# A decoder layer on eight cores: FFN1's first chunks woven into the modulation, the keys' rotation on VectorE, scores and GLU ahead of the retention state

## The chip, the cores and the metric

The kernel runs on the 8 cores of one Trainium2 chip. The cores don't talk to each other: each computes its own share of the tokens. The time is that of the slowest core, in microseconds (us) of device time, from one launch. Lower is better.

## The reference, cut to what matters

One layer of a decoder (D = 1024, 512 prompt tokens, 8 sampled sequences of 4 tokens) in float32:

```python
mod = silu(c) @ w_ada + b_ada                       # 9 vectors of 1024: shift, scale, gate of three parts
x += 0.5 * g1 * swiglu(rms(x) * (1 + sc1) + sh1)    # FFN1: 1024 -> 2 x 2816 -> 1024
u, q, k, v, g = split((rms(x) * (1 + sc2) + sh2) @ w_in_mix)
y = gelu(s5_scan(u)); a, b = split(y @ s5_w_glu); s5_out = a * sigmoid(b)
S = sum over the past of rotary(k) * decay x v      # retention state
o = scores(q, k) v + (q * decay) S
x += g2 * ([s5_out, silu(g) * head_norm(o)] @ w_out_mix)
x += 0.5 * g3 * swiglu(rms(x) * (1 + sc3) + sh3)    # FFN2
y = rms(x) * (1 + scf) + shf
```

It returns y, the last states of the S5 scan and the retention states.

## The kernel before, in words

**Work by core.** Each core owns 80 tokens (72 of the prompt and 8 for sampled sequences), and recomputes FFN1 and the projections u, k, v for the other 432 tokens of the prompt behind its own, so that no state need be passed. FFN1 so runs on 512 tokens, FFN2 on the 80 own ones.

**Precision.** A float32 product is made of three single-pass ones: a weight chunk is split into a high part (copied by ScalarE, `split_hi`, L526) and a low part (the difference, VectorE, `split_lo`, L994), the activations likewise (`hl`), and TensorE adds high x high, high x low and low x high. Small matmuls run in plain float32, which is two records each in the trace.

**Chunks.** Weights come in chunks of up to 1 MiB (128 x 2048), in an order written out by hand, through SyncE's (SP's) one DMA queue (`load_chunk`, L376 to L388). A chunk's load waits until its buffer's last chunk is used. FFN1 goes in two halves j of 11 up chunks and 8 down chunks. An up chunk gives two sums of 512 tokens (`unit`, L1343 to L1357: 16 matmuls with the high part at L1351, 8 with the low at L1356, each twice). ScalarE takes Silu of the one (L626), VectorE multiplies the other to it (`h`, L1018), and both split the result into `hid` (L526, L1022). ScalarE's `split_hi` of the next chunk stands in its queue behind the `hid` copy of this one.

**Modulation.** Of the 88 tiles of 128 modulation values the 16 of the first norm's shift and scale are made by TensorE, from eight 1 MiB loads `ada_pe`: four blocks of 512 columns, with the 2 vectors of c as stationary operand (`mod_block`, L1384), copied as 2 rows of PSUM, and transposed back (L1396). The other 72 are products on VectorE with a broadcast row of c (`c_row`, `ada_product`, L797, 144 of them, four to a 1 MiB load `ada`), spread over FFN1 by `ada_share`, up to five a chunk.

**Start.** ScalarE squares x (L543), VectorE adds the squares (L823), TensorE sums over partitions (L1329), ScalarE and VectorE make the factor, TensorE spreads it (L1336), VectorE scales all tiles (L858) and, once all 16 modulation tiles are there, hi (L566) and lo (L863) parts are made tile by tile. `first_pair` (L1362 to L1376) takes chunk 0 as they come.

**Mixer.** u and k are projected, the S5 sums over the past are made between k's matmuls, then q and v (L1509, L1570). VectorE turns the inputs (`turn_inputs`, L1119 to L1126), scans (L1172) and rotates back (L1181 to L1186). GpSimd rotates the keys (`rotate_k`, L503 to L508) meanwhile. Then on TensorE: y (L1604), g's projection, k's transposes (L1613), S (L1619), the scores (L1625), the two GLU chunks (L1634), o (L1643), the new state (L1653), and the output projection in four parts (`out_part`, L1656). VectorE makes the product of the GLU's halves (L1229) and the head norm (from L1233). ScalarE's Sigmoid (L739) stands behind `split_late(0)`, the high part of FFN2's first chunk.

**FFN2.** Chunks rotate through ten buffers; `split_late(n)` splits them, `late_chunk` (L1719, L1722) multiplies. A pair of chunks gives 256 hidden columns, whose product (L1310) is transposed by TensorE (L1708) behind the next pair.

## Time and profile before

| | us |
|---|---|
| median of 3 runs (683.83 to 686.55) | 685.75 |
| the profiled execution | 686.09 |
| its span on the slowest core (core 5) | 684.1 |
| spans of all cores | 671.8 to 684.1 |
| TensorE busy | 637.2 (93%) |
| VectorE busy | 530.5 (78%) |
| ScalarE busy | 249.4 (36%) |
| GpSimd busy | 227.6 (33%) |

Times in the rows below are from the start of the span of core 5; 2.0 us of the profiled execution lie around the span. In rows, PE is TensorE (PEld its weight loads), DVE VectorE, ACT ScalarE, POOL GpSimd, and L a line of the kernel. A timeline row gives start, duration, engine, line, operation, output<-input, the count of instructions merged into it, and in brackets the idle time ahead of it and what ended it. Durations of merged rows are of the whole row. The mean duration of a matmul contains its way through the array, so a group's busy time over its count, not that mean, is the pace.

### The profile page before, as it was taken

To read this page: it belongs to the slowest core of one execution; us is meant where nothing else is said; L and a number is where in the kernel's file an instruction comes from. 1 tells how busy PE (TensorE), PEld (TensorE's weight loads), DVE (VectorE), ACT (ScalarE), POOL (GpSimd) and SP (SyncE) were. 2 spreads that over 40 slices of the span, in tenths; PEclk is the share of its full clock that TensorE was granted. 3 is DMA by queue.
4 is the path that set the end of the run, shared out by engine and by line. 5 is a ranking of instruction groups with operands and counts; after the bars stand their busy time and mean duration, and the time that the engine had idled before them with its cause. 6 is when DMAs were issued, how large, how long until landed. Compare 5 with 4: busy or idle time off the path is not lost.

```text
span 684.1 us, 9042 instructions; the slowest of 8 cores (671.8 to 684.1 us)
## 1 busy us (share of the span) xinstructions
PE 637.2 (93%) x3514; PEld 483.5 (71%) x3514; DVE 530.5 (78%) x767; ACT 249.4 (36%) x312; POOL 227.6 (33%) x302
## 2 busy tenths in 40 slices
PE   4799999999999899999999899999978948899995
PEld 0137888888887688888888689887856947566663
DVE  0348989999689899999996666567699247999883
ACT  1346234313211122221321445672221153677752
POOL 0000003999999999970000000250196000000000
PEclk9899999999999999999999999999999979999997
DMA  8995686889456666573854123322633697699950
GB/s 259 333 329 175 189 243 181 208 233 291 153 192 201 215 243 237 197 253 137 295 192 162 43 85 104 123 68 96 229 132 122 211 322 275 206 315 349 339 236 20
DMA packets 20634, 140.09 MB, mean 205 GB/s; under 512 B 2544, under 2 KB 2800, under 8 KB 5488
## 3 DMA queue, kind: packets, MB, share of 16 engines
q1 hardware_dynamic: 20592, 139.52, 62.0%
q8 instruction: 28, 0.46, 0.3%
q14 instruction: 14, 0.11, 0.1%
HBM read 138.61 MB, written 0.90 MB: 204 GB/s over the span
## 4 chain that ended last, share of the span: by engine, by line
PE 70%; DVE 14%; DMA 9%; issue 3%; ACT 2%; SPq 1%; DVEq 0%; ACTq 0%
PE acc L1351 26%; PE acc L1356 13%; PE acc L1719 5%; PE acc L1509 5%; DVE pn L797 4%; DMA late<-in_ada_pe 3%; PE pn L1719 3%; DMA raw<-in_down 3%; PE acc L1722 3%; PE acc L1389 2%; DMA late_eighth<-in_up 2%; PE pn L1509 2%; PE acc L1570 2%; PE acc L1454 2%; DVE wlo L994 1%
## 5 line engine op out<-in xcount | busy, mean ns | idle before, releaser
L797 DVE SCALAR_TENSOR_TENSOR pn<-ada,c_row 128x1024 f32<-128x1024 f32 x144 | 182.9, 1270 | 3.2
L1351 PE MATMUL acc<-hl,whi 128*128 128x512 f32 x672 | 164.2, 396 | 0.0
L1351 PEld LDWEIGHTS acc<-hl,whi 128*128 128x128 f32 x672 | 126.6, 188 | 30.9
L526 ACT ACTIVATE whi<-raw 128x2048 fp32r<-128x2048 f32 (+2 forms) x46 | 77.3, 1682 | 57.2 <-DMA raw<-in_down 40.3
L994 DVE TENSOR_TENSOR wlo<-raw,whi 128x2048 fp32r<-128x2048 f32 (+2 forms) x41 | 84.3, 2055 | 12.2 <-ACT whi L526 9.8
L1356 PE MATMUL acc<-hl,wlo 128*128 128x512 f32 x336 | 85.5, 396 | 0.0
L1351 PE MATMUL acc<-hid,whi 128*128 128x512 f32 x308 | 76.2, 403 | 2.1 <-ACT whi L526 2.1
L1356 PEld LDWEIGHTS acc<-hl,wlo 128*128 128x128 f32 x336 | 63.3, 188 | 15.4
L1351 PEld LDWEIGHTS acc<-hid,whi 128*128 128x128 f32 x308 | 59.0, 192 | 17.3 <-ACT whi L526 3.0
L526 ACT ACTIVATE hid<-h 128x512 fp32r<-128x512 f32 x22 | 13.9, 633 | 149.4 <-DVE h L1018 149.4
L487 POOL TENSOR_TENSOR hl<-h,hl 128x256 fp32r<-128x256 f32 (+1 forms) x16 | 12.6, 788 | 139.3 <-ACT hl L526 139.1
L1509 PE MATMUL acc<-whi,hl 128*128 128x512 f32 x128 | 40.6, 398 | 5.7 <-DVE prod L1122 4.1
L1356 PE MATMUL acc<-hid,wlo 128*128 128x512 f32 x154 | 40.2, 411 | 0.0
L472 POOL MEMSET epsm<- 128x4 f32 x1 | 0.1, 102 | 113.0 <-ACT s5pow L636 113.0
L1356 PEld LDWEIGHTS acc<-hid,wlo 128*128 128x128 f32 x154 | 29.9, 196 | 7.1
L1509 PEld LDWEIGHTS acc<-whi,hl 128*128 128x128 f32 x128 | 23.7, 188 | 12.1 <-issue 4.3
L543 ACT ACTIVATE tmp<-x 128x504 f32<-128x504 f32 x14 | 8.7, 622 | 54.6 <-DVEq L1042 33.4
L468 POOL TENSOR_TENSOR et<-u_o,k_o 128x4 f32<-128x4 f32 (+6 forms) x28 | 24.1, 861 | 2.2
L1018 DVE TENSOR_TENSOR h<-tmp,acc 128x512 f32<-128x512 f32 x22 | 15.1, 687 | 12.4 <-PE acc L1356 8.1
L466 POOL TENSOR_TENSOR q_o<-et,s5pow 128x4 f32<-128x4 f32 (+6 forms) x28 | 24.2, 866 | 0.0
L1389 PE MATMUL acc<-ada_pe,prm 128*2 128x512 f32 x32 | 16.2, 670 | 8.6 <-DMA ada_pe<-in_ada_pe 8.6
L469 POOL TENSOR_TENSOR et<-q_o,swp 128x4 f32<-128x4 f32 (+6 forms) x28 | 22.5, 802 | 0.0
(365 smaller groups left out, 1060.1 us busy)
## 6 DMA issues: line engine op xcount, KB each, us to landing
ada<-in_ada SPq DMA_DIRECT2D x36, 1024.0 KB, 6.6
raw<-in_up SPq DMA_DIRECT2D x28, 1024.0 KB, 8.7
raw<-in_down SPq DMA_DIRECT2D x16, 704.0 KB, 7.4
late<-in_up SPq DMA_DIRECT2D x9, 1024.0 KB, 16.0
raw<-in_proj SPq DMA_DIRECT2D x8, 1024.0 KB, 5.3
ada_pe<-in_ada_pe SPq DMA_DIRECT2D x4, 1024.0 KB, 11.7
late<-in_ada_pe SPq DMA_DIRECT2D x4, 1024.0 KB, 27.1
more<-in_up SPq DMA_DIRECT2D x4, 1024.0 KB, 14.2
```

What stands on the lines that cost most here:

```text
L466: st.mark(tt(ri, er, qi, ALU.mult))
L468: st.mark(tt(et[:, 0, s, n:2 * n], rr, ii, ALU.subtract))
L469: st.step(tt(et[:, 1, s, n:2 * n], ri, ir, ALU.add))
L526: return fn(out, in_, ACT.Copy, scale=scale)
L797: ins = stt(out=junk, in0=ada[i % 2][:, k], scalar=1.0, in1=c_row[:, c], op0=ALU.mult, op1=ALU.mult, accum_out=mod[:, ADA_DVE[2 * i + k], ...
L994: tt(low(c)[:, at:n], buffer(c)[:, at:n], high(c)[:, at:n].bitcast(F32), ALU.subtract).then_inc(lo_ready, 1)
L1351: mm(bank(n), w_of(whi[c % HI], t), rhs[:, t, part], start=(t == 0 and part == 0), stop=False)
L1356: ins = mm(bank(n), w_of(low(c), t), rhs[:, t, 0], start=False, stop=(t == tiles - 1))
L1389: ins = mm(acc[i // 2][0:NC_, i % 2], cs[:, k], ada_pe[slot][:, 512 * (k % 4):512 * (k % 4 + 1)], start=(k == 0), stop=(k == DT - 1))
L1509: ins = mm(to, hl[:, k, part, P * t:P * (t + 1)], w, start=(k == 0 and n == 0), stop=(k == DT - 1 and n == 2))
L1719: mm(to[0:OS], x_hl[:, part], whi_late[n % 4][:, at:at + 512], start=first and part == 0, stop=False)
L1722: ins = mm(to[0:OS], x_hl[:, 0], low(c)[:, at:at + 512], start=False, stop=last)
```

## The change

**Start.** The 16 modulation tiles come as eight loads, each with shift and scale of one tile t (256 columns). `mod_tile(t)` multiplies them with c padded to 32 columns, four k's into four 32-partition strips of PSUM, ScalarE copies the 128 x 256 result, and `turn_mod` sums the strips and transposes with a small matrix `pick`. VectorE norms and modulates tile by tile, and TensorE takes chunks 0 and 1 of FFN1 over each tile as it comes. The squares have a buffer each and are summed by TensorE over tiles too; x comes in two halves ahead of all weights, and its first 8 tokens are copied rather than loaded. Chunk 3 gets a place of its own (7), so loads of chunks 4 to 6 are one ahead; lc is loaded later, once chunk 3 is used. In FFN1's first iteration VectorE's ada products stand ahead of chunk 2's low part.

**Mixer.** The keys' rotation goes to VectorE: tile 0 ahead of its wait for y, tiles 1 to 3 behind q's decay. `turn_inputs(2)` goes ahead of the low part of v's first chunk, and ScalarE's `split_hi(PV)` ahead of its copies of k. TensorE has the scores and the GLU ahead of S, and `out_part(0, 0)` ahead of o. The Sigmoid stands ahead of `split_late(0)` and has a buffer (u_o) that is free earlier; VectorE's product of the GLU ahead of its addition to S. SP's wait for ssm_ready moves behind the loads up to FFN2's chunk 3. VectorE's splits of late chunks 0 to 3 stand one place later each.

SyncE: the order of the first loads, and of the later ones:

```diff
             sp.dma_start(prm[:], a["prm"]).then_inc(prm_in, 16)
-            for i in range(4):
+            for s in range(2):
+                t = slice(DT // 2 * s, DT // 2 * (s + 1))
+                sp.dma_start(x[:, t], a["x"].rearrange("p (t n) -> p t n", t=DT)[:, t]).then_inc(x_in[s], 16)
+            load_ada_pe(0)
+            load_chunk(0)
+            load_ada_pe(1)
+            load_ada_pe(2)
+            load_chunk(1)
+            for i in range(3, DT):
                 load_ada_pe(i)
-            sp.dma_start(x[:], a["x"].rearrange("p (t n) -> p t n", t=DT)).then_inc(x_in, 16)
-            sp.dma_start(x_g[:], a["x_g"].rearrange("p (t n) -> p t n", t=DT)).then_inc(x_in, 16)
-            for i in range(4, 2 * ADA_BLOCKS):
-                load_ada_pe(i)
-            load_chunk(0)
-            load_chunk(1)
+            load_chunk(2)
             sp.dma_start(c_row[:], a["c"].rearrange("p (c k) -> p c k", c=NC_)).then_inc(c_in, 16)
-            load_chunk(2)
-            sp.dma_start(lc[:], a["s5_c"].rearrange("p (t r c) -> p t r c", t=NT, r=2)).then_inc(lc_in, 16)
+            load_chunk(RAW)
...
+                if c < 2 * RAW:
+                    load_chunk(c + 1)
                 load_ada_until(before.stop)
-                load_chunk(c)
+                if c > 2 * RAW:
+                    load_chunk(c)
                 load_ada_until(after.stop)
                 if c == DOWN[0]:
                     sp.dma_start(cst[:], a["cst"]).then_inc(cst_in, 16)
+                    sp.wait_ge(*used(RAW))
+                    sp.dma_start(lc[:], a["s5_c"].rearrange("p (t r c) -> p t r c", t=NT, r=2)).then_inc(lc_in, 16)
                     sp.dma_start(b_raw[:], a["s5_b"].rearrange("p (r t c) -> p r t c", r=2, t=NT)).then_inc(bb_in, 16)
...
-            sp.wait_ge(ssm_ready, 1)
-            sp.dma_start(a["ssm"], ssm_out[:].rearrange("p r t w -> p (r t w)")).then_inc(stored, 16)
             for c in range(OUT + 1, CHUNKS):
+                if c == UP2 + 4:
+                    sp.wait_ge(ssm_ready, 1)
+                    sp.dma_start(a["ssm"], ssm_out[:].rearrange("p r t w -> p (r t w)")).then_inc(stored, 16)
```

The keys' rotation of one tile, now on VectorE (GpSimd's `rotate_k`, L495 to L513, goes):

```diff
+                cos, sin = (cstv(n)[:, HEADS * HD * t:HEADS * HD * (t + 1)].rearrange("p (h d) -> p h d", h=HEADS)
+                            for n in ("rk_cos", "rk_sin"))
+                st.mark(tt(kr_tmp[:, 0], k[:, :, 0], cos, ALU.mult))
+                st.mark(tt(kr_tmp[:, 1], k[:, :, 1], sin, ALU.mult))
+                st.mark(tt(kr_tmp[:, 2], k[:, :, 0], sin, ALU.mult))
+                st.step(tt(kr_tmp[:, 3], k[:, :, 1], cos, ALU.mult))
+                st.mark(tt(k[:, :, 0], kr_tmp[:, 0], kr_tmp[:, 1], ALU.subtract))
+                st.step(tt(k[:, :, 1], kr_tmp[:, 2], kr_tmp[:, 3], ALU.add))
```

ScalarE: start, and mixer:

```diff
-            act.wait_ge(x_in, 32)
+            fn(rms[:, 0:1], eps_t[:], ACT.Sqrt)
             for m in range(DT):
                 square(0, m)
...
-                copy(mod_rows[:, 512 * i:512 * (i + 1)], acc[i // 2][0:NC_, i % 2]).then_inc(mod_rows_act, 1)
+            act.wait_ge(sq_used, DT)
+            fn(rms[:, 0:2], acc[0][:, :, 0], ACT.Sqrt, bias=eps_t[:])
+            fn(rms[:, 2:4], acc[1][:, :, 0], ACT.Sqrt, bias=eps_t[:]).then_inc(root_ready, 1)
+
+            def read_mod_rows(t):
+
+                act.wait_ge(mod_rows_done, t + 1)
+                if t >= 2:
+                    act.wait_ge(mod_turn_done, t - 1)
+                copy(mod_rows[t % 2], mod_out[t % 2]).then_inc(mod_rows_read, 1)
+            read_mod_rows(0)
+            split_hi(0)
+            hi_tile(0)
+            read_mod_rows(1)
+            hi_tile(1)
             read_mod_rows(2)
-            split_hi(0)
+            hi_tile(2)
+            split_hi(1)
             read_mod_rows(3)
-            act.wait_ge(shift_ready, 1)
-            hi_tile(0)
-            hi_group(0)
-            for t in range(1, DT):
+            read_mod_rows(4)
+            for t in range(3, DT - 2):
                 hi_tile(t)
-            split_hi(1)
+                read_mod_rows(t + 2)
+            hi_tile(DT - 2)
+            hi_tile(DT - 1)
             act.wait_ge(c_in, 16)
             fn(c_row[:], c_row[:], ACT.Silu).then_inc(c_ready, 1)
+            split_hi(2)
...
 
+            split_hi(PV)
...
             split_late(0)
-            act.wait_ge(late_done, 1)
-            act.wait_ge(s_done, 1)
-            fn(sig[:], own4(own_a), ACT.Sigmoid).then_inc(sig_ready, 1)
             split_late(1)
             split_late(2)
-            fn(rms[:, 0:1], eps_t[:], ACT.Sqrt)
```

VectorE: start and the first chunks:

```diff
+            def norm_tile(t):
+                st.mark(stt(out=xr[:, t], in0=x[:, t], scalar=prmv("gain")[:, t:t + 1], in1=pn0, op0=ALU.mult, op1=ALU.mult))
...
+            def modulate_tile(t):
+
+                dve.wait_ge(mod_turn_done, t + 1)
+                sh, sc = mod[:, SH1 + t], mod[:, SC1 + t]
+                st.mark(v.tensor_scalar(sh, mod_turned[:, 0], prmv("bias")[:, SH1 + t:SH1 + t + 1], None, ALU.add))
+                v.tensor_scalar(sc, mod_turned[:, 1], prmv("bias")[:, SC1 + t:SC1 + t + 1], 1.0, ALU.add, ALU.add).then_inc(mod_turn_read, 1)
+                dve.wait_ge(mod_turn_read, t + 1)
+                st.wait()
+                st.mark(v.tensor_scalar(nt[t % 2][:, 0:GB], xr[:, t, 0:GB], sc[:, 1:2], sh[:, 1:2], ALU.mult, ALU.add))
+                v.tensor_scalar(nt[t % 2][:, GB:TOK], xr[:, t, GB:TOK], sc[:, 0:1], sh[:, 0:1], ALU.mult, ALU.add).then_inc(nt_ready, 1)
 
             def lo_tile(t):
                 dve.wait_ge(h_hi_ready, t + 1)
-                stt(out=hl[:, t, 1, GB:TOK], in0=nt[:, t, GB:TOK], scalar=mod[:, SH1 + t, 0:1], in1=hl[:, t, 0, GB:TOK].bitcast(F32),
-                    op0=ALU.add, op1=ALU.subtract).then_inc(h_lo_ready, 1)
+                dve.wait_ge(nt_ready, t + 1)
+                st.wait()
+                tt(hl[:, t, 1], nt[t % 2][:], hl[:, t, 0].bitcast(F32), ALU.subtract).then_inc(h_lo_ready, 1)
...
+            norm_tile(0)
+            for t in range(DT):
+                modulate_tile(t)
+                if t == 1:
+                    split_lo(0)
+                if t < DT - 1:
+                    norm_tile(t + 1)
+                lo_tile(t)
+                if t == 4:
+                    split_lo(1)
...
-                    split_lo(UP[j] + f + 1)
                     before, after = ada_share(j, f)
+                    if (j, f) == (0, 0):
+                        ada_products(before)
+                        split_lo(2)
+                        before = range(0)
+                    elif (j, f) != (0, 1):
+                        split_lo(UP[j] + f + 1)
                     ada_products(before)
```

VectorE: the mixer and the late splits:

```diff
             c_mul(v_in, v_in, enter[:, 0], enter[:, 1], c8)
+            turn_inputs(2)
             split_lo(PV)
-            turn_inputs(2)
...
+            rotate_k(0)
             dve.wait_ge(y_done, 1)
...
+            for t in range(1, 4):
+                rotate_k(t)
+            dve.sem_inc(rope_done, 1)
+            dve.wait_ge(sc_done, 1)
...
+            st.mark(v.tensor_copy(ssm_out[:, :, :, 0:2], z[:, :, :, NS - 1:NS + GB:GB]))
+            v.tensor_copy(ssm_out[:, :, :, 2], z[:, :, :, OS - 1]).then_inc(ssm_ready, 1)
...
+            dve.wait_ge(sig_ready, 1)
+            dve.wait_ge(late_done, 2)
+            tt(mix[:, 0:CT], sig[:], own4(own_b), ALU.mult).then_inc(mixed, 1)
             dve.wait_ge(s_done, 1)
             dve.wait_ge(s0_in, 16)
             tt(s0[:, 0], s0[:, 0], tok[2], ALU.add).then_inc(s_ready, 1)
...
-            split_late(0)
...
             residual(G2, tok[0:2], ((out_done, 1), (late_done, 4)), summed=False)
-            split_late(1)
+            split_late(0)
             residual(G2, (own_a, tok[3]), ((out_done, 2), (late_done, 6)))
...
             own_norm(0, SC3, SH3, nf, 2, split_normed)
+            split_late(1)
             split_late(2)
-            split_late(3)
...
             dve.sem_inc(snew_ready, 1)
+            split_late(3)
```

TensorE: start:

```diff
+            for m in range(DT):
+                pe.wait_ge(sq_ready, m + 1)
+                for c in range(4):
+                    ins = mm(tok[c][:, 0:1], xr[:, m, P * c:P * (c + 1)], prmv("mean")[:, 0:1], start=(m == 0), stop=(m == DT - 1))
+                ins.then_inc(sq_used, 1)
...
+            def mod_tile(t):
+
+                pe.wait_ge(ada_pe_in[t], 16)
+                if t >= 2:
+                    pe.wait_ge(mod_rows_read, t - 1)
+                for k in range(DT):
+                    q = k % 4
+                    ins = mm(mod_out[t % 2][32 * q:32 * q + 32], c_pad[:, k], ada_pe[t][:, k], start=(k < 4), stop=(k >= 4))
+                ins.then_inc(mod_rows_done, 1)
+
+            def turn_mod(t):
+                pe.wait_ge(mod_rows_read, t + 1)
+                if t:
+                    pe.wait_ge(mod_turn_read, t)
+                for w in range(2):
+                    ins = mm(mod_turned[:, w], mod_rows[t % 2][:, P * w:P * (w + 1)], prmv("pick"), start=True, stop=True)
+                ins.then_inc(mod_turn_done, 1)
+
+            def early_hi(c, t):
+
+                if t == 0:
+                    pe.wait_ge(hi_ready, c + 1)
+                for part, tiles in enumerate((h_hi_ready, h_lo_ready)):
+                    pe.wait_ge(tiles, t + 1)
+                    for s in range(2):
+                        mm(bank(2 * c + s), up_w(s)(whi[c], t), hl[:, t, part], start=(t == 0 and part == 0), stop=False)
+
+            def early_lo(c, s, t):
+                if t == 0 and s == 0:
+                    pe.wait_ge(lo_ready, c + 1)
+                ins = mm(bank(2 * c + s), up_w(s)(low(c), t), hl[:, t, 0], start=False, stop=(t == DT - 1))
+                if t == DT - 1:
+                    ins.then_inc(acc_ready, 1)
+
+            def early_lo_pair(t):
+                for s in range(2):
+                    early_lo(0, s, t)
+
+            mod_tile(0)
+            spread_factor(1, range(4))
+            turn_mod(0)
+            for _ in range(3):
+                mm(own_b, ident, x[:, 0], start=True, stop=True)
+            early_hi(0, 0)
+            mod_tile(1)
+            turn_mod(1)
+            mod_tile(2)
+            early_hi(0, 1)
+            turn_mod(2)
+            early_lo_pair(0)
+            early_lo_pair(1)
+            early_hi(0, 2)
+            early_lo_pair(2)
+            early_hi(1, 0)
+            mod_tile(3)
+            early_hi(1, 1)
+            turn_mod(3)
+            early_hi(1, 2)
+            mod_tile(4)
+            turn_mod(4)
+            for t in range(3, DT - 1):
+                early_hi(0, t)
+                early_hi(1, t)
+                if t < DT - 2:
+                    mod_tile(t + 2)
+                early_lo_pair(t)
+                if t < DT - 2:
+                    turn_mod(t + 2)
+            early_hi(0, DT - 1)
+            early_lo_pair(DT - 1)
+            early_hi(1, DT - 1)
...
+                    early_lo(1, s, t)
...
-                    if j == 0 and f == 0:
-                        first_pair()
+                    if j == 0 and f < 2:
```

TensorE: mixer:

```diff
-            pe.wait_ge(rope_done, 1)
...
-            ins.then_inc(s_done, 1)
-
             pe.wait_ge(qd_ready, 2)
             for h in range(HEADS):
...
                 ins.then_inc(late_done, 1)
...
+            pe.wait_ge(rope_done, 1)
+            for h in range(HEADS):
...
+            ins.then_inc(s_done, 1)
+
+            out_part(0, 0)
...
-            out_part(0, 0)
```

## Rows read from the trace of the kernel before

**Rows 1.** The cores: span and mean granted TensorE clock.

```profile
core 5: 684.1 us, clock 0.971
```

**Rows 2.** The chain of waits, in order of time: start, duration, what.

```profile
62.69 3.75 PE acc L1351 x16
...
118.92 3.74 PE acc L1351 x16
...
534.86 16.40 DMA late_eighth<-in_up
```

**Rows 3.** The timeline of the start.

```profile
8.60 16.17 PE L1389 MATMUL acc<-ada_pe,prm 128*2 128x512 f32 x32 [8.60 <-DMA ada_pe<-in_ada_pe]
...
36.65 1.05 PE L1329 MATMUL pn<-prm,h 128*128 128x1 f32 x8
...
40.95 1.91 ACT L526 ACTIVATE whi<-raw 128x2048 fp32r<-128x2048 f32 x1 [0.81 <-DMA raw<-in_up]
...
55.31 1.28 ACT L598 ACT_TABLE_LOAD   x1
```

**Rows 4.** Groups of TensorE's instructions by line and form: busy us, mean ns.

```profile
L1570 PE MATMUL acc<-nf,raw 128*64 128x80 f32 x128 | 4.6, 233 | 0.0
...
L1604 PE MATMUL pn<-z,lc 128*32 128x80 f32 x64 | 1.6, 237 | 1.3 <-DVEq L1187 1.3
```

**Rows 5.** The timeline of VectorE and ScalarE in FFN1's first chunks.

```profile
68.65 2.28 DVE L994 TENSOR_TENSOR wlo<-raw,whi 128x2048 fp32r<-128x2048 f32 x1
...
74.82 0.69 DVE L1018 TENSOR_TENSOR h<-tmp,acc 128x512 f32<-128x512 f32 x1
...
78.67 2.28 DVE L994 TENSOR_TENSOR wlo<-raw,whi 128x2048 fp32r<-128x2048 f32 x1
...
100.98 0.17 DVE L893 TENSOR_SCALAR s5t<-s5t 128x16 f32<-128x16 f32 x1
...
108.70 0.69 DVE L1018 TENSOR_TENSOR h<-tmp,acc 128x512 f32<-128x512 f32 x1
...
113.32 1.91 ACT L526 ACTIVATE whi<-raw 128x2048 fp32r<-128x2048 f32 x1
```

**Rows 6.** Windows of 3 us: PE, PEld, DVE, ACT, POOL, granted clock, DMA share, GB/s.

```profile
27.00:30.00 3.00, 1.43 (x2) 0.21 (x3) 1.98 (x3) 2.00 (x7) 0.00 (x0) 0.50 1.00 341
```

**Rows 7.** The timeline of the mixer.

```profile
503.13 0.73 PE L1509 MATMUL acc<-whi,hl 128*128 128x512 f32 x2 [1.90 <-DVE prod L1122]
...
505.52 6.41 DVE L1172 TENSOR_TENSOR_SCAN z<-a_tab,zero,z 128x1280 f32<-128x1280 f32 x2
...
514.54 1.35 DVE L1181 TENSOR_TENSOR rot<-z,et 128x640 f32<-128x640 f32 x1
514.76 0.70 PE L1509 MATMUL acc<-whi,hl 128*128 128x512 f32 x2 [1.60 <-DVE more_lo L994]
...
524.77 0.81 DVE L1183 TENSOR_TENSOR rot<-z,et 128x640 f32<-128x640 f32 x1
...
526.09 0.80 PE L1604 MATMUL pn<-z,lc 128*32 128x80 f32 x32
...
529.52 0.48 DVE L1197 TENSOR_TENSOR y_o<-u_o,prm 128x320 f32<-128x320 f32 x1
...
533.46 0.63 PE L1613 MATMUL acc<-prm,k_o 128*80 128x128 f32 x4
...
545.44 1.95 PE L1653 MATMUL pn<-vt,ko 80*128 80x128 f32 x16
...
555.83 0.88 DVE L1233 BATCH_NORM_STATS2 stat<-acc 80x6 f32<-80x128 f32 x4
...
555.97 0.80 PE L1570 MATMUL acc<-mix,more 128*64 128x80 f32 x8 [8.57 <-DVE mix L1229]
...
567.13 1.88 PE L1570 MATMUL acc<-mix,late 128*64 128x80 f32 x48 [1.54 <-issue]
```

**Rows 8.** The timeline of FFN2's start.

```profile
588.59 0.36 PE L1708 MATMUL acc<-prm,res_rows 80*128 80x80 f32 x2 [2.02 <-DVE res_rows L1310]
```

239 lines of the change are left out of this document (81 added, 158 removed).

## The prediction

> **What bounds the kernel now.** I read the cores first: core 5 is the slowest [rows 1], and the sum is made on it. Then the chain of waits in order of time. TensorE carries it nearly everywhere: from 62.69 on, a chunk of FFN1's up projection takes (118.92 - 62.69) / 5 = 11.25 us without a wait [rows 2]. So a microsecond taken ahead of FFN1 comes off the end, if the other engines keep step. The chain leaves TensorE where the change works: before the first FFN1 matmul, and late, where a chunk of FFN2 is 16.40 us on its way [rows 2].
>
> **Start: arrivals.** Weights stream without a pause. The first ada_pe MiB is there at 8.60, after 1.28 MiB in all; chunk 0 is split on arrival at 40.95, after 11.31 [rows 3]: 3.23 us per MiB. In the new order the last ada_pe tile comes after 12.28 MiB, c_row after 14.28, the first ada chunk after 16.28: at 44.1, 50.6 and 57.0. The dropped x_g transfer (32 KB) and lc's later place I cost at nothing: chunks there are loaded two ahead. Uncovered, lc's 0.5 MiB would cost 1.6.
>
> **Start: the modulation's matmuls.** Total columns stay: 32 matmuls of 512 before, 64 of 256 now, each of two records. A 512-column record takes 0.43 at full clock (16.17 us for 32, the first six at half speed) [rows 3], so a new tile of 16 records takes 3.4 us one after another. But they go to four 32-column strips. The nearest rows are y's product, 25 ns for an 80-column record in such strips, and 36 ns in 64-column ones [rows 4]; one after another it would be 67. So I take 0.37 of 3.4 = 1.3 us, between 0.85 (four at once) and 3.4; two at once give 1.9. y's strips begin at 526.09 right behind full-width matmuls, with no gap [rows 7]. The Trainium skill (TensorEngine Tiling (Array Packing), Key Properties) says that a change of tiling mode drains TensorE, and each of the eight tiles makes two. By it the start would be longer by 16 drains; by the trace each is too short to see.
>
> **Start: the chain.** Squares are now summed by TensorE, four matmuls a tile, and four take 1.05 [rows 3]. x's first half lands at 8.5, and ScalarE has squared a tile by 9.2. Eight tiles are 8.4, and 2 more while the clock is low: 19.5. Factor, first tile, spread, norm, modulation, hi and lo part: first FFN1 matmul about 24.5. Then each tile is a round trip: lo part 0.75, two matmuls 0.5, four for chunk 1 0.95, the modulation tile two ahead 1.3, ScalarE's copy of its rows 0.4 and of the hi part 0.6 (scaled from 1.91 for 2,048 columns [rows 5]): 4.5. ScalarE's order makes it one: hi of tile t+1 stands behind the rows of t+2. Earlier, VectorE's first weight split (2.2) stands ahead of lo of tile 1. I get hi of tile 3 at 42.5, of tile 6 at 56.0, of tile 7 at 58.2. TensorE then needs 6.4: chunk 1 ends at 64.6, not at 62.69 + 11.25 = 73.9. That would be 9.3.
>
> **What VectorE leaves of it.** c_row's Silu stands behind hi of tile 7: a table load of 1.28 and 1.9 [rows 3, 5], so 61.4, and the first ada product waits for it. From there VectorE is the bound for some chunks. One costs it 10.0 us, split to split, of which split, three products and h are 6.8 [rows 5]; ScalarE splits the next chunk behind h (2.5 with its copy). Chunk 3 can start at 61.4 + 10.0 + 4.6 + 2.5 = 78.5, where TensorE is ready at 75.8. Chunk 4's h starts after 10.0 + 7.8 (no split) + 10.0 + 10.0 + 2.0 (a dozen steps of 0.17 [rows 5]) + 6.2 = 46.0, and chunk 6's split ends 6.5 behind that, as now (108.70 to 115.23 [rows 5]): 113.9. Chunk 6 starts at 118.92 now [rows 2]. Gain 5.0; after it VectorE's 10.0 fits under 11.25. Bounds: 9.4 if ada's landing at 57.0 is the limit; 0.8 with 1.9 a tile (seven on the path); 5.0 - 14.7 = -9.7 with 3.4. For a spell at low clock I take off 1.0: behind a pause it is 0.50 at 27 to 30 [rows 6]. **4.0.**
>
> **Mixer.** v's projection loses two waits, 1.90 and 1.60 [rows 7]: turn_inputs(2) goes ahead of the split, and GpSimd no longer works beside VectorE, whose 128x640 products take 1.35 with it and 0.81 alone [rows 7]. ScalarE's split ahead of k's copies costs 0.9, half of itself. q's projection, which needs k's first copies, then ends at 498.3 and v's follows at once: 96 matmuls at 11.25 / 48 = 0.234 are 22.5, so 520.8, where it ends at 526.09 now. VectorE has turned the inputs by 500.1; from there the scans (6.4 [rows 7]), the split (2.3) and the S5 rotation (12 x 0.84 = 10.1) reach 518.9. So y doesn't wait. It takes 1.6 and g's projection 4.7: 527.1, where the transposes begin at 533.46 now [rows 7].
>
> rotate_k on VectorE is 6 operations of 256 columns a tile: 320 take 0.48 [rows 7], so 2.3 a tile, at most 2.9, at least 1.9. The first hides behind y's matmuls to within 0.6. The others end at 532.8, while TensorE has transposes, scores and GLU until 532.9; at 2.9 it waits 2. The work from 533.46 to 545.44 stays, 12.0 [rows 7], with out's first quarter, 2.2, in it: 541.3. From the statistics to the end of out 13.2 go by (555.83 to 569.01 [rows 7]): 554.5. **14.5.** Most is the gap: TensorE idles 8.57 until 555.97 [rows 7], as the Sigmoid stands behind ScalarE's split_late(0), and that behind the chunk issued at 534.86 [rows 2]. Now the Sigmoid is first, and SP's wait for ssm_ready moves behind seven loads, which start at 521; out's 3 MiB take 9.7 and are there by 531.
>
> **FFN2.** VectorE's late splits move back by one place, so one more (2.28) stands ahead of the product for which TensorE already waits 2.02 [rows 8]: **-2.2**, at best 0.
>
> **Sum.** 4.0 + 14.5 - 2.2 = 16.3 off the profiled execution's 686.1: 669.8. The median of the runs is 0.35 lower: 669.5.
>
> **Rivals.** (a) The modulation tiles run two at once, or the drains count: start 0.8 - 1.0, total 12: 673.6; at one after another -10.7, total 1.6: 684. For it: a matmul's two records lie in one strip and must follow one another; against: y's have four in a row in one strip, and still come every 25 ns [rows 4]. 0.20, of it 0.04 for the far end. (b) The start is bound by arrivals: +9.4, no clock spell: 664. For it: four at once; against: ScalarE's round trip. 0.15. (c) The gap is not removed but handed over: rope_done late on a slow VectorE (2) and out's chunks late, or another core, where the gap is shorter, becomes the slowest. Only half of the 14.5: 677. 0.12. (d) The change doesn't do what it says: ScalarE and VectorE fall so far behind that FFN1 from chunk 3 on runs no earlier than now, and only the mixer gains: 686.1 - 12.3 = 673.8. For it: 4.3 of the start's 9.3 are lost so already. Its time is that of (a), and it is counted there. (e) Slower: the interleaved start runs at half clock. Its 35 us of TensorE work from 20 on become 70, of which the pauses take 9: chunk 1 ends at 90.6, 16.7 later than now, total 16.7 - 12.3 = 4.4 slower: 690. It decides from 12.3 us lost, half of that work at half clock. For it: the 0.50 behind pauses [rows 6]; against: it lasts some 6 us there. 0.04.
>
> **Numbers.** The forecast has 0.49, (a) to (e) the rest. The range leaves out most of (e) and the far end of (a): 661 to 680. Over 0.5% (3.4 us, about what a measurement can tell from no change) faster: the forecast, (b), (a) but for its far end and (c) but for 0.01: 0.49 + 0.15 + 0.16 + 0.11 = 0.91. Within it: those two, 0.05. Slower: (e), 0.04.
>
> **What would show it.** Right: first FFN1 matmul near 24.5, chunk 1's end near 64.6, a wait of some 3 us of TensorE for ScalarE's split ahead of chunk 3 and a shorter one ahead of chunk 6; the Sigmoid before any late split, no gap over 3 us between GLU and out; S right behind GLU; a longer wait at FFN2's first transposition. Wrong: a modulation tile over 2 us, a clock of 0.50 over much of 20 to 60, TensorE waiting for rope_done or for out's weights.

## The result, and the profile after

The median of 8 runs is 683.62 us (681.02 to 684.59), where the kernel before has 685.75 in 8 runs beside it. The ratio is 0.9964, with a 95% interval of 0.9946 to 0.9982: some 2 us faster, where 16 were forecast, and above the range of 661 to 680. The profiled execution took 684.19, its slowest core is now core 7:

```profile
core 0: 670.6 us, clock 0.983
core 7: 682.4 us, clock 0.977
```

Four of the experiments below (e9 to e12) ran while some cores of the chip were held back, and have no ratio; their traces are read on the cores that were not, or ahead of it.

Cores are again up to 12 us apart, so the table has means over all eight of the start times in their timelines (us). The three columns with "to" are stretches.

| | FFN1's first matmul | chunk 1 ends | first down chunk | u's second chunk | u's second chunk to y | y to FFN2 | FFN2 to last transposition | last transposition |
|---|---|---|---|---|---|---|---|---|
| before | 48.8 | 72.9 | 174.1 | 439.6 | 82.9 | 47.3 | 99.7 | 669.5 |
| after | 30.4 | 74.8 | 182.8 | 446.7 | 77.3 | 42.9 | 101.7 | 668.7 |

(Chunk 1's end of before is chunk 0's, 61.7, and the 11.25 of [rows 2]. u's second chunk is the second chunk of weights in u's projection. What is called the last transposition, here and in the expectations, is TensorE's last row, the sum for the last norm behind the last transposition.) So the start is 1.9 later, not 9.3 earlier, FFN1 loses another 6.8 up to its first down chunk, the mixer gives back 5.6 and 4.4, and FFN2 takes 2.0.

**The start** of the changed kernel, TensorE's timeline on core 7 (start, duration, line, output<-input, count, and in brackets the idle time before):

```profile
9.63 13.78 PE L1392 MATMUL acc<-prm,et 128*128 128x1 f32 x64 [9.63 <-ACT et L537]
23.34 1.93 PE L1403 MATMUL acc<-ada_pe,c_pad 128*32 128x256 f32 x16
...
26.12 0.85 PE L1411 MATMUL pn<-prm,tmp 128*128 128x2 f32 x4
26.83 3.94 PE L1438 MATMUL acc<-x,prm 128*128 128x512 f32 x6
30.21 1.49 PE L1421 MATMUL acc<-hl,whi 128*128 128x512 f32 x4
31.63 1.07 PE L1403 MATMUL acc<-ada_pe,c_pad 128*32 128x256 f32 x16
...
38.71 1.22 PE L1421 MATMUL acc<-hl,whi 128*128 128x512 f32 x2 [1.98 <-DVE hl L881]
39.73 0.85 PE L1411 MATMUL pn<-prm,tmp 128*128 128x2 f32 x4
...
48.70 0.50 PE L1411 MATMUL pn<-prm,tmp 128*128 128x2 f32 x4
...
54.60 1.07 PE L1403 MATMUL acc<-ada_pe,c_pad 128*32 128x256 f32 x16
...
59.02 1.07 PE L1403 MATMUL acc<-ada_pe,c_pad 128*32 128x256 f32 x16
...
75.08 3.91 PE L1377 MATMUL acc<-hl,whi 128*128 128x512 f32 x16
```

The squares' 64 records take 13.78, 0.215 each, not 0.13. Then the same 16 records of a modulation tile are 1.93 long at 23.34 and 1.07 at 31.63. FFN1's first matmul stands at 30.21. VectorE then makes TensorE wait until 38.71 (1.98 here, 2.1 to 2.3 on the other cores), and everything is slow up to about 46: the turn of 4 records takes 0.85 at 39.73 and 0.50 at 48.70. Only from 54.60 on is a tile 4.42 (59.02 - 54.60). The windows of the same core show the granted clock (the number ahead of the DMA share):

```profile
24.00:27.00 3.00, 3.00 (x21) 1.99 (x14) 0.71 (x2) 1.66 (x2) 0.00 (x0) 1.00 0.95 314
...
36.00:39.00 3.00, 1.02 (x3) 0.29 (x2) 2.52 (x3) 0.00 (x0) 0.00 (x0) 0.50 1.01 350
39.00:42.00 3.00, 3.00 (x10) 2.39 (x9) 1.35 (x5) 0.23 (x1) 0.00 (x0) 0.50 1.03 350
...
45.00:48.00 3.00, 3.00 (x23) 1.71 (x23) 0.00 (x0) 0.20 (x1) 0.00 (x0) 0.81 0.95 303
```

From 36.0 to 46.1 it is 0.50, the lower level, 1.2 GHz. So it fell 0.7 before the long wait began, behind two shorter ones of TensorE for ScalarE (0.50 and 0.87), and the long wait isn't its only cause. Core 5 is alike; on the other six cores the clock fell at 37.1 to 41.2, during the long wait or behind it, and was low for 3.4 to 6.9. The mean of the eight is 6.8. At 24 to 27 the column says 1.00, yet the turn at 26.12 takes the 0.85 that it takes at 39.73 under 0.50: read durations there, not the column.

**FFN1.** VectorE's, TensorE's and SP's timelines on core 7:

```profile
71.89 1.23 DVE L803 SCALAR_TENSOR_TENSOR pn<-ada,c_row 128x1024 f32<-128x1024 f32 x1 [2.60 <-ACT c_row L605]
96.94 1.23 DVE L803 SCALAR_TENSOR_TENSOR pn<-ada,c_row 128x1024 f32<-128x1024 f32 x1 [2.37 <-DMA ada<-in_ada]
```

```profile
89.11 5.54 PE L1377 MATMUL acc<-hl,whi 128*128 128x512 f32 x16 [2.63 <-ACT whi L520]
...
126.95 5.53 PE L1377 MATMUL acc<-hl,whi 128*128 128x512 f32 x16 [2.35 <-ACT whi L520]
```

```profile
86.51 0.33 SPq L394 DMA_DIRECT2D raw<-in_up  x1
86.89 0.43 SPq L366 DMA_DIRECT2D ada<-in_ada  x1
87.36 0.43 SPq L394 DMA_DIRECT2D raw<-in_up  x1
```

The first ada product starts at 71.89, 3.2 ahead of chunk 1's end. TensorE waits 2.63 ahead of chunk 3 on every core, and on five (1, 2, 5, 6, 7) 2.35 to 2.65 ahead of chunk 6. Behind the first wait 16 records take 5.5 on six cores, behind the second on three (1, 5, 7), where they otherwise take 3.9; on cores 2 and 6 they take 4.0 both times. The five are the cores on which VectorE waits 2.0 to 3.1 for ada's fourth chunk. It was asked for at 86.89, between two chunks of weights, once SP's wait for the end of chunk 2 was over, and landed 10 us later (9.6 to 10.6 on the five cores, 7.2 to 7.8 on the other three).

**Mixer.** TensorE on core 7:

```profile
527.56 1.39 PE L1661 MATMUL pn<-z,lc 128*32 128x80 f32 x64
...
534.59 0.63 PE L1627 MATMUL acc<-y_o,raw 128*64 128x80 f32 x10
538.36 3.38 PE L1627 MATMUL acc<-y_o,raw 128*64 128x80 f32 x53 [3.14 <-issue]
...
545.92 2.72 PE L1701 MATMUL acc<-vt,kt 128*128 128x128 f32 x22 [0.59 <-issue]
...
557.99 0.67 PE L1729 MATMUL acc<-prm,on 80*128 80x80 f32 x4 [2.40 <-DVE on L1269]
```

v's projection has no wait. From y's start to the transposes it is 5.9, where [rows 7] have 7.4, and the gap ahead of out is gone: only 2.40 is left, for the head norm. New is a pause in the middle of GLU's first chunk, whose inputs were there for 10 records already. The profile puts it on nothing ("issue"), and behind it the clock of this core is at 0.50 once more:

```profile
536.00:538.00 2.00, 0.00 (x0) 0.00 (x0) 1.93 (x6) 0.00 (x0) 0.00 (x0) 0.92 1.03 262
538.00:540.00 2.00, 1.64 (x24) 1.65 (x26) 1.85 (x5) 0.00 (x0) 0.00 (x0) 0.50 0.96 295
```

All eight cores stop in GLU or ahead of S: 0.8 to 3.1 in one pause. In **FFN2** the wait of [rows 8] has become three, and the three together are 3.8 instead of 2.0:

```profile
578.84 1.15 PE L1780 MATMUL acc<-late_lo,nf_hl 128*80 128x512 f32 x4 [0.88 <-DVE late_lo L1248]
...
586.12 1.16 PE L1780 MATMUL acc<-wlo,nf_hl 128*80 128x512 f32 x4 [1.51 <-DVE wlo L1248]
588.65 0.36 PE L1766 MATMUL acc<-prm,res_rows 80*128 80x80 f32 x2 [1.38 <-DVE res_rows L1336]
```

### The profile page after: what moved, and what is told of

Same layout as the page of the kernel before. It is cut to its first block, busy times and chain, and to the rows that moved or that the text cites. A ratio compares the mean times of both kernels' runs of the same rounds, so it can differ in the third digit from the quotient of the medians.

```text
span 682.4 us, 9370 instructions; the slowest of 8 cores (670.0 to 682.4 us)
## 1 busy us (share of the span) xinstructions
PE 639.3 (94%) x3656; PEld 499.6 (73%) x3656; DVE 532.4 (78%) x809; ACT 248.5 (36%) x311; POOL 204.9 (30%) x278
## 4 chain that ended last, share of the span: by engine, by line
PE 71%; DVE 14%; DMA 8%; issue 4%; ACT 3%; SPq 0%; POOLq 0%; DVEq 0%; POOL 0%; ACTq 0%
PE acc L1377 21%; PE acc L1382 10%; PE acc L1566 8%; PE acc L1777 5%; DVE pn L803 5%; DMA raw<-in_down 5%; PE acc L1627 3%; PE pn L1777 3%; PE acc L1780 3%; DVE wlo L989 3%; PE acc L1421 2%; PE acc L1392 2%; PE acc L1511 2%; DMA ada<-in_ada 1%; ACT whi L520 1%
## 5 line engine op out<-in xcount | busy, mean ns | idle before, releaser
L1377 PE MATMUL acc<-hl,whi 128*128 128x512 f32 x640 | 159.7, 402 | 5.0 <-ACT whi L520 5.0
L1377 PEld LDWEIGHTS acc<-hl,whi 128*128 128x128 f32 x640 | 122.6, 192 | 35.9 <-ACT whi L520 5.9
L520 ACT ACTIVATE whi<-raw 128x2048 fp32r<-128x2048 f32 (+2 forms) x45 | 75.3, 1676 | 55.9 <-DMA raw<-in_down 40.9
L989 DVE TENSOR_TENSOR wlo<-raw,whi 128x2048 fp32r<-128x2048 f32 (+2 forms) x40 | 81.8, 2045 | 11.4 <-ACT whi L520 10.8
L1382 PE MATMUL acc<-hl,wlo 128*128 128x512 f32 x304 | 77.4, 396 | 0.0
L1377 PE MATMUL acc<-hid,whi 128*128 128x512 f32 x308 | 74.5, 397 | 1.5 <-ACT whi L520 1.5
L1382 PEld LDWEIGHTS acc<-hl,wlo 128*128 128x128 f32 x304 | 57.3, 188 | 14.0
L482 POOL TENSOR_TENSOR et<-u_o,k_o 128x4 f32<-128x4 f32 (+6 forms) x28 | 29.0, 1037 | 2.2
L478 POOL TENSOR_TENSOR u_o<-et,s5pow 128x4 f32<-128x4 f32 (+6 forms) x28 | 27.4, 978 | 2.3 <-POOL s5pow L469 0.2
L1421 PE MATMUL acc<-hl,whi 128*128 128x512 f32 x64 | 21.6, 461 | 3.4 <-DVE hl L881 2.5
L1392 PE MATMUL acc<-prm,et 128*128 128x1 f32 x64 | 13.8, 352 | 9.6 <-ACT et L537 9.6
```

Source lines behind the costliest of these rows:

```text
L478: st.mark(tt(rr, er, qr, ALU.mult))
L482: st.mark(tt(et[:, 0, s, n:2 * n], rr, ii, ALU.subtract))
L520: return fn(out, in_, ACT.Copy, scale=scale)
L989: tt(low(c)[:, at:n], buffer(c)[:, at:n], high(c)[:, at:n].bitcast(F32), ALU.subtract).then_inc(lo_ready, 1)
L1377: mm(bank(n), w_of(whi[c % HI], t), rhs[:, t, part], start=(t == 0 and part == 0), stop=False)
L1382: ins = mm(bank(n), w_of(low(c), t), rhs[:, t, 0], start=False, stop=(t == tiles - 1))
```

## The experiments

Ratios are to the kernel before, measured beside each run, with 95% intervals; the changed kernel has 0.9964. One per cent is 6.8 us.

### The two parts alone

`e1_start` has only the start, `e2_mixer` only the mixer and FFN2; each takes its lines of the diff and no others.

> Only the start of the change (squares summed on TensorE, modulation per tile, chunks 0 and 1 interleaved, the new order of loads), with the old mixer and the old places of FFN2's splits. Theory 1 (the start loses time): in the trace of the changed kernel the first down chunk of FFN1 begins 5.8 to 11.1 us later than before, core against core, and before's down phase gives little back: 7 to 10 us slower than before, 693 to 696 us, first down chunk at 180 to 185. Rival (the start is neutral, the mixer simply gained little): 684 to 688 us.

> Only the mixer's and FFN2's part of the change, with the old start. Theory 1: the mixer's 9 to 10 us (from the first matmul of u's projection to the first of FFN2: 136.3 us on average of the cores before, 126.3 after) come off, less 1 us in FFN2: 675 to 678 us. Rival (the mixer's gain comes only because its cores arrive late, or is handed over): 682 to 686 us.

Start alone: 1.0087 (1.0053 to 1.0121), 6 us slower, just under the 7 to 10 expected; first down chunk at 182.7 on average, as in the changed kernel. Mixer alone: 0.9801 (0.9774 to 0.9828), 13.6 us faster, where some 8 to 11 were expected, and close to the 12.3 of the prediction. So the start lost what the mixer won. But 6.0 - 13.6 is -7.6, and together they give -2.5: 5 us are missing, give or take some 3 by the three intervals. The traces agree: the mean span of the cores is 677.5 before, 4.6 more with the start, 11.9 less with the mixer and 2.0 less with both, so 5.3 are missing there. Some 3 of them lie between y and FFN2, where the mixer's part brings the mean from 47.3 to 40.9 with the old start, and from 46.1 to 42.9 with the new one. Some 2 lie between the first down chunk and u.

### What the start loses on TensorE

`e3_order`, its TensorE part (ScalarE splits chunk 1 ahead of tile 2, VectorE chunk 0 behind tile 1's lo part):

```diff
             turn_mod(0)
-            for _ in range(3):
-                mm(own_b, ident, x[:, 0], start=True, stop=True)
-            early_hi(0, 0)
             mod_tile(1)
             turn_mod(1)
+            early_hi(0, 0)
             mod_tile(2)
             early_hi(0, 1)
             turn_mod(2)
             early_lo_pair(0)
             early_lo_pair(1)
+            early_hi(1, 0)
             early_hi(0, 2)
             early_lo_pair(2)
-            early_hi(1, 0)
```

`e4_pairs`, VectorE and TensorE:

```diff
+            for m in range(0, DT, 2):
+                dve.wait_ge(sq_ready, m + 2)
+                tt(xr[:, m], xr[:, m], xr[:, m + 1], ALU.add).then_inc(pair_ready, 1)
...
-            for m in range(DT):
-                pe.wait_ge(sq_ready, m + 1)
+            for m in range(0, DT, 2):
+                pe.wait_ge(pair_ready, m // 2 + 1)
```

`e5_both` is both.

> The changed kernel with another order of the start: the second modulation tile stands in the place of the three idle matmuls and its rows are turned ahead of chunk 0's first matmuls, chunk 0's split stands behind the lo part of tile 1 on VectorE, and chunk 1's split and first matmul ahead of tile 2. The computation is whole. Theory 2 (a pause of 2 to 3 us at 36, and the clock at 0.50 from 36 to 47 behind it, cost half of what the start misses): no clock of 0.50 in the start, chunk 1 ends at 65 to 68 instead of 75.1, first ada product at 62 to 65 instead of 71.9, and as VectorE moves along with TensorE the whole of it reaches the end: 674 to 677 us. Rival A (VectorE, not TensorE, bounds FFN1 and hangs on the landing of ada's chunks): chunk 1 ends earlier, but chunk 6 does not, 681 to 684. Rival B (the new start holds a low clock wherever it is put): chunk 1 at 72 or later, 681 to 684.

> The changed kernel, with VectorE adding the squares of two tiles before TensorE sums them: 16 matmuls of one column instead of 32. The computation is whole. Theory 3 (the loads of 128x128 weights, 0.19 us each, two for each matmul, bound the squares: 13.8 us where I had taken 8.4): the squares end at 17.2 to 18 instead of 23.4, all behind them moves by 5 to 6, total 677 to 680 us. Rival (something else is late next: the arrival of the modulation's weights, or the pause of TensorE grows by as much): 681 to 684 us.

> Both of the start's edits together: VectorE adds squares in pairs, and the order of e3 (no idle matmuls, second modulation tile early, chunk 0's split behind the lo part). Theory: the two losses lie one behind the other on TensorE (squares until 23.4, pause and low clock from 36 on), so they add: against the changed kernel, e3 gave 7.3 and e4 6.4 at chunk 1's end on average of the cores; both give 12 to 14, chunk 1 ends at 61 to 63, total 1.3 to 1.6 per cent under e3's and e4's ratios minus what the first down chunk already lost to stalls: ratio to before 0.972 to 0.978. Rival (the arrival of the modulation's weights, 3.2 us for each MiB, takes over): chunk 1 ends at 64 to 66, ratio 0.980 to 0.984.

| | ratio | first FFN1 matmul | chunk 1 ends | first down chunk |
|---|---|---|---|---|
| after | 0.9964 | 30.4 | 74.8 | 182.8 |
| e3 | 0.9864 (0.9835 to 0.9893) | 29.7 | 67.5 | 175.5 |
| e4 | 0.9865 (0.9829 to 0.9901) | 24.4 | 68.4 | 175.8 |
| e5 | 0.9740 (0.9713 to 0.9767) | 24.7 | 62.2 | 169.8 |

Each gives 6.8 us of time, both together 15.3, give or take some 2.5: the losses stand one behind the other. The times of all three came out as expected or a little better. In e3 the long pause is gone on all cores, and the clock of 0.50 on six of them; on cores 4 and 7 it still holds for 3.3 from about 30 on, behind a wait for ScalarE of 1.2 and 1.5 that is 0.5 on the others. Core 5 shows no 0.50 (windows), though now the second tile and chunk 0's first matmuls run at the length of the low level (timeline). e3 moves several things at once, so the pause and the low clock around it are not priced apart.

```profile
36.00:39.00 3.00, 2.92 (x18) 1.58 (x21) 1.39 (x3) 0.63 (x1) 0.00 (x0) 1.00 1.01 336
```

```profile
26.18 1.93 PE L1403 MATMUL acc<-ada_pe,c_pad 128*32 128x256 f32 x16
...
29.49 2.05 PE L1421 MATMUL acc<-hl,whi 128*128 128x512 f32 x4
...
33.34 1.20 PE L1421 MATMUL acc<-hl,whi 128*128 128x512 f32 x4
```

In e4 the pace of the squares stays, and only their number halves (core 4): the cost is that of a record, not of an arrival. ScalarE's rows in the changed kernel say the same: its last squares are there at 14.7, and TensorE works on them until 23.4.

```profile
10.81 6.97 PE L1396 MATMUL acc<-prm,et 128*128 128x1 f32 x32 [10.81 <-DVE et L981]
```

```profile
12.55 2.19 ACT L537 ACTIVATE et<-x 128x512 f32<-128x512 f32 x4 [1.50 <-DMA x<-in_x]
```

What makes a record dear shows in the weight loads of one line, in the changed kernel and in the one before (durations least, median and greatest in ns, first and last start):

```profile
L1392 PEld LDWEIGHTS acc<-prm,et x64: 287/333/333, 9.6 to 23.0; 128*128 128x128 f32 x64
```

```profile
L1329 PEld LDWEIGHTS pn<-prm,h x16: 186/192/193, 36.6 to 441.6; 128*128 128x128 f32 x16
```

The same load of 128x128 weights takes 333 here and 192 there, 1.7 times as long, like the modulation tile (1.93 to 1.07) and the turn (0.85 to 0.50). The expectation of e4, that such loads cost 0.19 each and two a matmul, was right in its total by chance and wrong in its reason: the squares run wholly at the low level. The Trainium skill (TensorE: Matmul & The Clock Gate, What's actually happening) says that "the default state is throttled, and activity releases the throttle". The durations agree with the default; they stayed long until about 30, though TensorE was busy without a gap from 9.63 on.

### What VectorE and SP make of it

`e6_load6` asks for chunk 6 ahead of chunk 4. `e7_crow` makes c_row's Silu ahead of the last modulated rows and two ada products between VectorE's last tiles. `e8_best` has both, e5's edits, and c_row and ada's first chunk loaded ahead of chunks 2 and 3.

```diff
-                if c < 2 * RAW:
+                if c == RAW:
+                    load_chunk(2 * RAW)
+                if c < 2 * RAW - 1:
                     load_chunk(c + 1)
...
+                if t == DT - 3:
+                    act.wait_ge(c_in, 16)
+                    fn(c_row[:], c_row[:], ACT.Silu).then_inc(c_ready, 1)
                 read_mod_rows(t + 2)
```

> The changed kernel with one load moved: chunk 6 is asked for ahead of chunk 4 (its buffer is chunk 0's, free at 71), not behind chunk 5. The computation is whole. Theory 4 (three transfers of one MiB issued within 0.9 us at 86.5 make ada's fourth chunk land 10 us later; VectorE waits for it 2.0 to 3.1 us on cores 1, 2, 5, 6 and 7 of the changed kernel, and exactly those cores have TensorE's second wait, ahead of chunk 6): no wait of VectorE for ada near 97, no wait of TensorE near 127 on any core, first down chunk at 179 to 181 on all of them instead of up to 185, total 3 to 5 us less than the changed kernel: ratio to before 0.990 to 0.993. Rival (the wait at chunk 6 comes from VectorE's work, the dozen small steps of the angles): no change, 0.995 to 0.998.

> The changed kernel with c_row's Silu ahead of the last modulated rows (ScalarE idles there from 61 to 65), and two of the ada products between VectorE's last tiles. The computation is whole. Theory 5 (VectorE's lag, 3.2 us of lead where before it had 14, makes the wait of 2.63 ahead of chunk 3, and 1.6 more at low clock behind it): VectorE is 3.9 us earlier, no wait ahead of chunk 3, a wait ahead of chunk 6 on the cores where ada lands late; total 3 to 5 us less: ratio 0.989 to 0.993. Rival (the wait ahead of chunk 3 hangs on ScalarE's order alone): it stays at 2.63, ratio 0.995 to 0.998.

> All four edits of the start: pairs, order, chunk 6's early load, c_row early, and c_row and ada's first chunk loaded ahead of chunks 2 and 3. Theory: 12 to 14 us at chunk 1's end and no wait in FFN1's first half (4 to 8 us): 16 to 20 us under the changed kernel, ratio to before 0.966 to 0.972. Rival (arrivals bound it): ratio 0.975 to 0.980.

e6: 0.9939 (0.9897 to 0.9980), e7: 0.9967 (0.9931 to 1.0003); neither can be told from the changed kernel. In e6 VectorE still waits for ada on six cores, up to 2.3 (3.1 in the changed kernel), so the load of chunk 6 was at most a part of the cause. In e7 the wait ahead of chunk 3 is gone on all cores, as theory 5 had it, and no gain can be measured. On core 0 VectorE, now ahead, waits for the same chunk of ada, and TensorE behind it, ahead of chunk 4, which the expectation of e9 calls 5 (timelines; the second ends with the stretch shown):

```profile
99.05 1.23 DVE L805 SCALAR_TENSOR_TENSOR pn<-ada,c_row 128x1024 f32<-128x1024 f32 x1 [5.34 <-DMA ada<-in_ada]
```

```profile
103.58 4.63 PE L1382 MATMUL acc<-hl,whi 128*128 128x512 f32 x10 [4.41 <-ACT whi L521]
```

e8: 0.9730 (0.9708 to 0.9753), short of the 0.966 to 0.972 expected and no better than e5: its edits beyond e5's bring nothing that can be measured. Hence the next edit, SP asking for ada's fourth chunk ahead of chunk 5, in `e9_ada_first` and `e13_ada_again` on top of e8, in `e10_after_ada` with e6's on the changed kernel.

```diff
+                if c == RAW + 1:
+                    load_ada_until(before.stop)
                 if c < 2 * RAW - 1:
                     load_chunk(c + 1)
```

> The kernel of e8 with one more change on SP: ada's fourth chunk is asked for ahead of chunk 5, whose load waits for the end of chunk 2. Theory 4, mended (not the load of chunk 6 but SP's wait for chunk 2 in front of ada's chunk makes it late: in e7 and e8 VectorE was ahead and then waited 2 to 5 us for ada, and TensorE for that ahead of chunk 5, up to 4.4, and again ahead of chunk 6, 2.6): VectorE's waits for ada under 1 us, at most one wait of TensorE in FFN1's first ten chunks, first down chunk at 164 to 168 instead of 171 on average; ratio to before 0.965 to 0.970. Rival (VectorE's work is the bound all the same): no change, 0.971 to 0.975.

> The changed kernel with chunk 6's load ahead of chunk 4's and ada's fourth chunk ahead of chunk 5's. The computation is whole. Theory 4, mended: VectorE waits for ada on no core, the wait of TensorE ahead of chunk 6 is gone on the five cores or is what VectorE's own lag leaves, first down chunk at 179 to 181 on all, ratio 0.988 to 0.992. Rival: VectorE frees that buffer only 0.6 us before chunk 2 ends, so little changes, 0.993 to 0.997.

> The kernel of e9 once more, for its time. In e9's trace the two cores at full clock began the first down chunk at 164.6 and 166.6 (e8: 170.9 on average), with one wait of 1.5 us ahead of chunk 6 and none ahead of chunk 5. Theory: 4 to 5 us under e8, ratio 0.965 to 0.970. Rival (given back in the down phase, where DMA bounds): 0.971 to 0.975.

e9 and e10 have no ratio. In e10's trace VectorE waits for ada on no core, TensorE ahead of chunk 6 on four cores for 1.5 and on four not at all, and the first down chunk is at 180.6 on average and 182.1 at most (182.8 and 185.2 in the changed kernel). What SP's order did shows in its rows on core 7:

```profile
86.63 0.33 SPq L366 DMA_DIRECT2D ada<-in_ada  x1
87.25 0.33 SPq L394 DMA_DIRECT2D raw<-in_up  x1
```

The chunk is asked for hardly earlier than in the changed kernel, 86.63 and not 86.89. There VectorE had read its buffer's last part by 85.9, so SP's wait made it 1.0 late at most. But in e10 no chunk of weights is asked for just ahead of it and only one behind it, and it lands 4.8 to 6.9 after it was asked for, not 7.2 to 10.6. So in the changed kernel it was late by its neighbours more than by SP's wait. Where VectorE is ahead, the wait counts: e8 asks for the chunk at 75.0 on average, e13 at 70.5.

That chunk is also only a part of the second wait. The 1.5 stands in e10 on just the four cores (0, 1, 2, 7) on which the 16 records behind the first wait took 4.0; on the others they took 5.5, and TensorE came that much later. That fits VectorE's own lag, the rival of e6; no run takes it away alone. In e13 a wait of 2.3 ahead of chunk 6 is there on all eight cores. The worth in time is small: e13 begins the first down chunk at 168.5, where e8 has 170.9 and e5 169.8, and has 0.9745 (0.9693 to 0.9798), where 0.965 to 0.970 was expected. That is in the range of its rival, but the reason of the rival, time given back in the down phase, doesn't show: from the first down chunk to u's second chunk it is 264.1 there and 263.9 in e8.

### The pause on nothing

`e11_hold` and `e15_hold_again` are one edit of the changed kernel, `e16_mixer_hold` the same on e2:

```diff
+            sp.wait_ge(late_done, 1)
             for c in range(OUT + 1, CHUNKS):
```

> The changed kernel with SP held, ahead of out's second chunk of weights, until GLU's first half is done: the DMA engines have nothing to do while TensorE works on g, the scores and GLU. The computation is whole. Theory 5 (the pause of 0.8 to 3.1 us that the profile puts on nothing, in GLU or ahead of S, is TensorE waiting for its own instructions, whose 16-KB packets queue behind weights): no such pause in GLU and at S on any core; out_part(0, 1) or FFN2 may wait for weights instead, total within 3 us of the changed kernel. Rival (the pause is in TensorE itself, from the dense run of short matmuls): it stays, 0.8 to 3 us on the late cores.

> The changed kernel with SP held ahead of out's second chunk until GLU's first half is done: e11 once more, for its time. In e11's trace none of the 8 cores had the pause of TensorE that the profile puts on nothing (the changed kernel: all 8, 0.8 to 3.1 us). Theory 5 (these pauses and the low clock behind them take what the mixer lacks with the new start): 2.5 to 4 us under the changed kernel, ratio 0.990 to 0.993. Rival: the slowest cores gain under 1 us, 0.995 to 0.998, and the mixer's missing share lies elsewhere.

> The kernel of e2 (old start, new mixer) with the same hold of SP. Its pauses are smaller (0.8 to 1.4 us on five cores). Theory 5: 0.5 to 1.5 us under e2, ratio 0.978 to 0.9795. Rival: no change or slower, 0.980 to 0.983.

In the traces of e15 and e16 no core pauses in GLU or ahead of S, sixteen of sixteen, and none does in those of e11 and e14, which has the same hold. On core 2 of e15 the DMA engines rest (windows; the last two numbers are their share and GB/s), and GLU runs through in two rows (timeline):

```profile
532.00:534.00 2.00, 2.00 (x57) 1.92 (x56) 1.93 (x7) 0.86 (x1) 0.00 (x0) 1.00 0.00 0
534.00:536.00 2.00, 2.00 (x65) 2.00 (x60) 1.97 (x6) 1.36 (x2) 0.00 (x0) 1.00 0.03 8
```

```profile
532.14 2.44 PE L1628 MATMUL acc<-y_o,raw 128*64 128x80 f32 x64
534.41 2.38 PE L1628 MATMUL acc<-y_o,more 128*64 128x80 f32 x64
```

So the pause needs a busy DMA. It comes back where weights flow again: on cores 1 and 3 of e16 in the output projection, 2.0 and 1.5. That TensorE waits for its own instructions fits a further row, one packet of the instruction queue on core 7 of the changed kernel in the half microsecond from 535.5, inside the pause, among weights (queue, kind: packets, MB, share):

```profile
q1 hardware_dynamic: 16, 0.13, 90.4%
q8 instruction: 1, 0.02, 11.5%
```

The Trainium skill (Runtime: NRT & Kernel Launch, Instruction fetch mechanics) says that an engine's instructions are refilled in blocks of 16 KiB by a DMA queue of its own, which agrees with that packet. It also says that the fetch is hidden by the pace of issue, which these pauses speak against. The times of the packets of queue q8 in the traces bear the reading out. On core 7 the packet runs from 535.99 to 536.91, and the pause ends at 538.36, 1.44 behind it. The changed kernel has 12 pauses of over 0.5 on nothing between y and FFN2, on all eight cores, and each ends 1.16 to 1.51 behind the end of such a packet, though packets are 6 us and more apart. In all runs together there are 124, and each ends 0.94 to 1.57 behind one. So the packet ends the pause; by how much the weights delay it is not measured apart.

From y to FFN2 the mean falls from 42.9 to 40.6 in e15; with the old start the hold makes 40.6 of 40.9. The time follows less: e15 has 0.9941 (0.9920 to 0.9962), between theory and rival, whose interval overlaps that of the changed kernel, and e16 0.9837 (0.9793 to 0.9881), not faster than e2; four of its cores waited 1.6 to 2.5 for a chunk's split near 231, long before the hold, where one of e2's did, for 0.8. Of the 5 us that were missing, the pauses so hold about 2 by the traces; the times alone can't tell that from nothing.

### FFN2's splits

`e12_splits` and `e18_splits_again` are one edit on the changed kernel, `e17_start_splits` the same on e13, `e14_final` on e13 with e11's hold: split 0 goes ahead of the statistics and each other one place forward.

```diff
             tt(s0[:, 0], s0[:, 0], tok[2], ALU.add).then_inc(s_ready, 1)
+            split_late(0)
```

> The changed kernel with VectorE's late splits each one place forward again: split 0 in its idle time ahead of the statistics, 1 ahead of the second residual, 2 and 3 ahead of s_new. The computation is whole. Theory 6 (one split more ahead of FFN2's first product costs 2.2 us: from FFN2's first matmul to the last transposition 99.7 us on average of the cores before, 101.7 after): 99.5 to 100 us there, and no more than 0.5 us lost ahead of the statistics; ratio 0.992 to 0.995. Rival (the split makes the statistics late by as much): 0.996 to 0.998.

> The changed kernel with the late splits one place forward, e12 once more for its time. In e12 the four cores at full clock had 100.5 us from FFN2's first matmul to the last transposition (the changed kernel 101.7, before 99.7), and two of them waited 0.8 us more for the statistics. Theory 6: 1 to 2 us under the changed kernel, ratio 0.993 to 0.995. Rival: 0.996 to 0.998.

> The kernel of e13 with the late splits one place forward as in e12, without the hold. In e14 the held chunk made split 0 late and the statistics with it, by 7 to 10 us. Theory (without the hold the chunk is there in time): no wait of over 3.5 us ahead of the transposes of the normed heads, FFN2 1.2 to 2 us shorter: ratio 0.970 to 0.973. Rival (the split makes the statistics late on some cores, and the slowest core sets the time): 0.974 to 0.978.

> All that was found, together: e9's start, SP held during GLU as in e11, and the late splits one place forward as in e12. Theory: 4 to 5 us under e8 from SP's order, 1 to 2 from the pauses (late cores), 1.5 to 2 from the splits: ratio 0.960 to 0.966. Rival (the hold makes FFN2 wait for its weights): 0.967 to 0.972.

e12 has no ratio. e18: 0.9953 (0.9932 to 0.9974), not to be told from the changed kernel, and between theory and rival. FFN2 is 99.9 us there instead of 101.7, the 2.0 wait is back as the only one, but on four cores TensorE's wait for the head norm is 3.0 to 3.5 instead of 2.4. e17: 0.9736 (0.9703 to 0.9769), with that wait at 3.1 to 5.9. e14, which is e17 with the hold, was expected at 0.960 to 0.966 and is the slowest of those with the mended start, 0.9830 (0.9785 to 0.9876). On its core 5 ScalarE waits for the held chunk, VectorE's split for ScalarE, the statistics stand behind the split, and TensorE waits 11.52:

```profile
539.96 1.91 ACT L528 ACTIVATE whi_c<-late_eighth 128x2048 fp32r<-128x2048 f32 x1 [14.89 <-DMA late_eighth<-in_up]
```

```profile
541.90 2.29 DVE L1263 TENSOR_TENSOR late_eighth_lo<-late_eighth,whi_c 128x2048 fp32r<-128x2048 f32 x1 [12.13 <-ACT whi_c L528]
```

```profile
548.25 0.79 PE L1742 MATMUL acc<-prm,on 80*128 80x80 f32 x4 [11.52 <-DVE on L1285]
```

That is the gap of the kernel before, made again: work that can wait for a transfer, ahead of work that can't.

The best versions, e5, e8, e13 and e17, lie at 0.973 to 0.9745 with overlapping intervals, 18 us under before and 15 under the changed kernel. e5 needs the fewest edits of them.

## Why the prediction was wrong

**Arrivals**: not the limit, as forecast; the DMA engines were idle from 60 to 75.

**Modulation's matmuls**: 1.07 a tile at full clock, forecast 1.3; the drains of rival (a) don't show in that. The round trip is 4.42, forecast 4.5.

**The start's chain is the step that failed.** It had the squares at 8.4 with 2 for a low clock, so until 19.5; they took 13.78, until 23.4. I had the pace of a record from a row in full swing and the low clock as a small addition, where it held for all of the squares, the first tile and the three idle matmuls: FFN1 began at 30.2, not at 24.5. It then had only 1.0 for a spell at low clock behind a pause. VectorE's split ahead of the lo part of tile 1, which the text names, made a pause of 2.0, and around it the clock was low for 10 us (6.8 on the mean of the cores): hi of tile 3 came at 51.6, not 42.5, and chunk 1 ended at 75.1, not at 64.6. These 10.5 are the larger part of the miss. e3, e4 and e5 show it: without the two losses chunk 1 ends at 62.2 on average.

**VectorE's lag** was right in its mechanism: the first ada product 3.2 ahead of chunk 1's end both in the sum and in the trace, the wait ahead of chunk 3 forecast at 2.7 and measured at 2.63. That ahead of chunk 6 comes out of the sum at 1.6 (113.9, less 78.5 and three chunks of 11.25); it was 2.35, and 1.5 in e10, where ada is in time. Not in the sum were the low clock behind the waits, 1.6 each time, and the two chunks of weights beside ada's, which make it late.

**Mixer**: forecast 14.5, less 2.2 in FFN2: 12.3. Alone they gave 13.6. v's projection, y and g, and the gap came out as written: 22.5 from 505.07 to 527.56, 5.9 where I had 6.3, and no wait but 2.40 for the head norm; none for rope_done or for out's weights, as rival (c) had it. With the new start it was 8.4 (0.9964 over 1.0087). About 2 of the difference is the pause of TensorE, which no step had; near 1 is that of the kernel before, too, five cores paused on nothing (0.8 to 1.9 between S and out), and of e1's only two, so that there was less to win; the rest, some 2, lies between the first down chunk and u, where waits change from run to run, and stays open.

**FFN2**: forecast -2.2, measured -2.0.

**Rivals.** (d) is the nearest: FFN1 is no earlier from chunk 3 on, by a lag of the whole start. I had it at 673.8 with no loss against before. What came is between it and (e), whose mechanism, half clock in the start, did happen over the squares and over another 10 us, and which I gave 0.04. The sum of errors was taken as if the steps were independent: but most waits on TensorE cost their own length and then some low clock.

## What to carry to other kernels

Price TensorE's work near a start, or behind any pause, by rows that stand there too; the wait of 2.6 here cost 4.2 on six of eight cores. When many short matmuls are put side by side, leave room in the DMA queues, but hold no load that an in-order engine will wait for ahead of urgent work (e14). When one engine's lag is mended, look at once at what SP's queue has in front of and beside that engine's next transfer. A blocked load keeps back those behind it, and loads asked for together make each other late, so that the gain comes out as another wait.

## What the runs showed of the hardware

The granted clock reads 1.00 up to 36 us on core 7 of the changed kernel, while matmuls, turns and loads take 1.7 to 1.8 times their later time until about 30; durations show the low level where the column doesn't. Idle matmuls put in ahead of FFN1 took 0.66 a record and saved little: without them (e3) the low level lasted to 33, and the start was still 7 shorter. Short matmuls in a dense row stopped for 0.8 to 3.1 us with the DMA engines over 0.9 busy, and on none of 16 cores (e15, e16) with them at rest; each of 124 such stops in all runs ended 0.94 to 1.57 us behind a 16-KB packet of the instruction queue. A 1 MiB load landed 4.8 to 6.9 us after it was asked for with one other load of that size just behind it (e10), and 7.2 to 10.6 with one on either side (the changed kernel).
